# Transposing the attention probabilities of units 0 to 53 by DMA in an eight-core hybrid encoder layer

## What was changed

For units 0 to 53 SyncE issues one transposing DMA of P (128 x 1536, bf16) into PT (128 x 12 x 128); TensorE's twelve transposes and ScalarE's two copies of these units go. Units 54 to 63 keep them. The DMA waits until the unit's P is scaled and until the values of two units earlier have read PT. P loses its padding, so that the four heads lie 384 columns apart: the 385th column of each exponential (the sink) falls on the first column of the next head, and the exponentials of one unit wait for each other. Cut to its core:

```diff
+BY_DMA = 54
 ...
-            if 2 <= n < 66:
+            if BY_DMA + 2 <= n < 66:
                 o.extend([("pt", n - 2, 0), ("pt", n - 2, 1)])
 ...
-        PT = [at(f"PT{i}", Z + (63488, 91808)[i], [128, 3, 512], BF16) for i in range(2)]
+        PT = [at(f"PT{i}", Z + (63488, 91808)[i], [128, 12, 128], BF16) for i in range(2)]
-        P = [at(f"P{i}", Z + 80928 + 3136 * i, [128, 4, 392], BF16) for i in range(2)]
+        P = [at(f"P{i}", Z + 80928 + 3136 * i, [128, 1544], BF16) for i in range(2)]
 ...
+            def transpose_p(t):                                   # on SyncE
+                n = t - LAG - 2
+                if 0 <= n < BY_DMA:
+                    e.wait_ge(pnorm_done, 4 * n + 4)
+                    if n >= 2:
+                        e.wait_ge(pe_unit, unit_value[("pv", n - 2)])
+                    e.dma_start_transpose(out=PT[n % 2][:, :, :], in_=P[n % 2][:, 0:1536]).then_inc(pt_in[n % 2], 16)
 ...
+                transpose_p(t)
                 mix_of_step(t)
 ...
             def values(n):
-                e.wait_ge(pt_done, 2 * n + 2)
+                if n < BY_DMA:
+                    e.wait_ge(pt_in[n % 2], 16 * (n // 2 + 1))
+                else:
+                    e.wait_ge(pt_done, 2 * (n - BY_DMA) + 2)
+                pt = PT[n % 2][:, :, :].rearrange("p (h b) q -> p b h q", b=3)
                 for b in range(3):
-                    ins = e.matmul(pb[:, :], ..., rhs=PT[n % 2][:, b, :], start=(b == 0), stop=(b == 2))
+                    ins = e.matmul(pb[:, :], ..., rhs=pt[:, b, :, :], start=(b == 0), stop=(b == 2))
 ...
             def exps(n):
-                if n >= 2:
+                if 2 <= n < BY_DMA + 2:
+                    e.wait_ge(pt_in[n % 2], 16 * (n // 2))
+                elif n >= 2:
                     e.wait_ge(pe_unit, unit_value[("pt", n - 2, 1)])
                 for hh in range(4):
-                    e.activation(out=P[n % 2][:, hh, 0:385], in_=sc[:, hh, :], func=AF.Exp, ...).then_inc(exp_done, 1)
+                    if hh > 0:
+                        e.wait_ge(exp_done, 4 * n + hh)
+                    e.activation(out=P[n % 2][:, 384 * hh:384 * hh + 385], in_=sc[:, hh, :], func=AF.Exp, ...).then_inc(exp_done, 1)
 ...
-                if 3 <= n < 67:
+                if BY_DMA + 3 <= n < 67:
                     pt_copy(n - 3)
```

More of the change, by code:

```diff
@@ L414, in build_nc @@
         mix_out = [sem(f"mix_out{i}") for i in range(2)]
+        pt_in = [sem(f"pt_in{i}") for i in range(2)]
         hc_in = [sem(f"hc_in{i}") for i in range(2)]
@@ L463, in emptied @@
             if kind == "pt":
-                return pt_done, 2 * a[0] + a[1] + 1
+                return pt_done, 2 * (a[0] - BY_DMA) + a[1] + 1
             if kind == "pv":
@@ L968, in transpose_p @@
                         for b in range(3):
-                            ins = e.transpose(out=pb[:, 256 * b + 128 * i:256 * b + 128 * i + 128], in_=P[n % 2][:, hh, 128 * b:128 * b + 128], identity=identb[:, :])
+                            ins = e.transpose(out=pb[:, 384 * i + 128 * b:384 * i + 128 * b + 128], in_=P[n % 2][:, 384 * hh + 128 * b:384 * hh + 128 * b + 128], identity=identb[:, :])
                     ins.then_inc(pe_unit, 1)
@@ L974, in values @@
                 pb = claim(("pv", n))
-                e.wait_ge(pt_done, 2 * n + 2)
+                if n < BY_DMA:
[3 more added lines that the diff above has]
+                pt = PT[n % 2][:, :, :].rearrange("p (h b) q -> p b h q", b=3)
                 for b in range(3):
-                    ins = e.matmul(pb[:, :], lhsT=vwin[j % 2][:, qb + b, kvh * 128:kvh * 128 + 128], rhs=PT[n % 2][:, b, :], start=(b == 0), stop=(b == 2))
+                    ins = e.matmul(pb[:, :], lhsT=vwin[j % 2][:, qb + b, kvh * 128:kvh * 128 + 128], rhs=pt[:, b, :, :], start=(b == 0), stop=(b == 2))
                 ins.then_inc(pe_unit, 1)
@@ L1137, in exps @@
                 e.wait_ge(nm_done, n + 1)
-                if n >= 2:
+                if 2 <= n < BY_DMA + 2:
+                    e.wait_ge(pt_in[n % 2], 16 * (n // 2))
+                elif n >= 2:
                     e.wait_ge(pe_unit, unit_value[("pt", n - 2, 1)])
                 for hh in range(4):
-                    e.activation(out=P[n % 2][:, hh, 0:385], in_=sc[:, hh, :], func=AF.Exp, bias=nm[n % 2][:, hh:hh + 1], scale=SCALE,
+                    if hh > 0:
+                        e.wait_ge(exp_done, 4 * n + hh)
+                    e.activation(out=P[n % 2][:, 384 * hh:384 * hh + 385], in_=sc[:, hh, :], func=AF.Exp, bias=nm[n % 2][:, hh:hh + 1], scale=SCALE,
                                  accum_out=den[n % 2][:, hh:hh + 1]).then_inc(exp_done, 1)
@@ L1146, in normalise @@
                 for hh in range(4):
-                    e.activation(out=P[n % 2][:, hh, 0:384], in_=P[n % 2][:, hh, 0:384], func=AF.Copy, scale=rden[n % 2][:, hh:hh + 1]).then_inc(pnorm_done, 1)
+                    e.activation(out=P[n % 2][:, 384 * hh:384 * hh + 384], in_=P[n % 2][:, 384 * hh:384 * hh + 384], func=AF.Copy, scale=rden[n % 2][:, hh:hh + 1]).then_inc(pnorm_done, 1)
             def pt_copy(n):
@@ L1153, in pt_copy @@
                         e.wait_ge(pe_unit, unit_value[("pv", n - 2)])
-                    e.activation(out=PT[n % 2][:, :, 256 * g:256 * g + 256],
-                                 in_=banks[bank_of[("pt", n, g)]][:, :].bitcast(BF16)[:, 0:768].rearrange("p (b x) -> p b x", b=3), func=AF.Copy).then_inc(pt_done, 1)
+                    e.activation(out=PT[n % 2][:, 6 * g:6 * g + 6, :],
+                                 in_=banks[bank_of[("pt", n, g)]][:, :].bitcast(BF16)[:, 0:768].rearrange("p (b x) -> p b x", b=6), func=AF.Copy).then_inc(pt_done, 1)
             def squares(j, chunks):
```

## The program it belongs to

```python
def banded_sink_attention(q, k, v, sink):        # window 128, blocks of 128, 4 query heads per kv head
    ...
    s = jnp.einsum("bnqkgd,bnjkd->bnkgqj", qb, kb).astype(jnp.float32) * scale
    s = jnp.where(valid, s, -1e30)
    m = jnp.maximum(jnp.max(s, axis=-1, keepdims=True), sink_f)
    p = jnp.exp(s - m)
    denom = jnp.sum(p, axis=-1, keepdims=True) + jnp.exp(sink_f - m)
    probs = (p / denom).astype(v.dtype)
    o = jnp.einsum("bnkgqj,bnjkd->bnqkgd", probs, vb)
    return o.reshape(B, S, D_ATTN)

attn_out = banded_sink_attention(q, k, v, sink) * jax.nn.silu(a_gate)
mix = jnp.concatenate([conv_out, attn_out], axis=-1) @ w_out
```

## Where the time went without the edit

| | us |
|---|---|
| time, median of 3 runs (lowest to highest) | 2048.26 (2047.2 to 2048.39) |
| the profiled execution: its time / span of its slowest core | 2046.43 / 2044.8 |
| spans of the other cores | 2036.0 to 2042.3 |
| PE busy, whole span | 1987.7 (97%) |
| PE busy, 1250 to 1400 us | 150.00 of 150 |
| ACT busy, 1250 to 1400 us | 130.79 of 150 |
| DVE busy, 1250 to 1400 us | 120.76 of 150 |
| mean DMA share, 1250 to 1400 us | 0.21 |

### Its profile

One profiled execution on the slowest core, in us unless ns is written; L12 is line 12 of the kernel. 1 busy time (PEld: TensorE's weight loads), 2 busy tenths in 40 slices (PEclk: granted clock), 3 DMA queues, 4 the chain that ended last, 5 costly groups with the idle time before them and its releaser, 6 DMA issues.

```text
span 2044.8 us, 33353 instructions; the slowest of 8 cores (2036.0 to 2044.8 us)
## 1 busy us (share of the span) xinstructions
PE 1987.7 (97%) x10752; PEld 978.0 (48%) x10752; DVE 1294.7 (63%) x1871; ACT 980.7 (48%) x1853; POOL 145.9 (7%) x229
## 2 busy tenths in 40 slices
PE   4999999999999999999999999999899999999998
PEld 3554555455545555544445555554444444444443
DVE  3446655666544556668888888788565575566563
ACT  4342343234101111159998888888753344345331
POOL 1100000000231312000000000000000000000000
PEclk9999999999999999999999999999999999999999
DMA  8975674465396785561134211215644443443333
GB/s 211 200 228 189 188 240 147 158 202 184 95 225 174 212 233 197 182 141 52 37 104 99 66 60 55 86 47 132 162 189 161 183 159 129 185 167 142 149 125 139
DMA packets 80791, 308.50 MB, mean 151 GB/s; under 512 B 8304, under 2 KB 41968, under 8 KB 56816
## 3 DMA queue, kind: packets, MB, share of 16 engines
q1 hardware_dynamic: 74864, 268.62, 37.9%
q0 software_dynamic: 5760, 37.75, 10.7%
HBM read 241.46 MB, written 102.50 MB: 168 GB/s over the span
## 4 chain that ended last, share of the span: by engine, by line
PE 92%; DMA 4%; DVE 2%; issue 1%; ACT 1%; DVEq 0%; SPq 0%; POOL 0%; POOLq 0%; ACTq 0%
PE bank L922 54%; PE bank L1023 22%; PE bank L1010 5%; DMA ws<-wsl 2%; PE bank L931 2%; PE bank L969 2%; PE bank L977 2%; PE bank L959 2%; PE bank L950 1%; PE bank L949 1%; PE bank L997 1%; PE bank L998 1%; DMA xinb<-xs 1%; DMA hx_d<-S 1%; DVE mx L1424 1%
## 5 line engine op out<-in xcount | busy, mean ns | idle before, releaser
L922 PE MATMUL bank<-hT,ws 128*128 128x512 bf16 x5376 | 1200.6, 381 | 16.1 <-DMA ws<-wsl 7.8
L922 PEld LDWEIGHTS bank<-hT,ws 128*128 128x128 bf16 x5376 | 523.8, 98 | 632.8 <-issue 28.9
L1130 ACT ACTIVATE th<-bank 128x512 f32<-128x512 f32 x200 | 116.0, 580 | 583.0 <-PE bank L922 568.7
L1023 PE MATMUL bank<-ws,mixC 128*128 128x512 bf16 x1024 | 241.9, 379 | 0.4 <-DVE mixC L1506 0.4
L1023 PE MATMUL bank<-ws,mixM 128*128 128x512 bf16 x1024 | 241.9, 379 | 0.0
L1199 ACT ACTIVATE junk<-r 128x512 bf16<-128x512 f32 x128 | 79.9, 624 | 284.9 <-DVE r L1517 257.7
L1517 DVE TENSOR_TENSOR r<-r,bank 128x512 f32<-128x512 f32 x128 | 86.8, 683 | 128.5 <-PE bank L1023 127.8
L1023 PEld LDWEIGHTS bank<-ws,mixC 128*128 128x128 bf16 x1024 | 100.1, 98 | 121.4 <-issue 0.9
L1023 PEld LDWEIGHTS bank<-ws,mixM 128*128 128x128 bf16 x1024 | 100.2, 98 | 120.8
L1141 ACT ACTIVATE P<-sc,nm 128x385 bf16<-128x385 f32 x256 | 154.8, 609 | 2.6 <-DVE nm L1426 1.0
L1359 DVE STREAM_TRANSPOSE S<-hst 128x512 bf16<-128x512 bf16 (+1 forms) x64 | 153.2, 2393 | 0.8
(11 more groups left out here) (111 smaller groups left out, 1839.4 us busy)
## 6 DMA issues: line engine op xcount, KB each, us to landing
ws<-wsl POOLq DMA_DIRECT2D x32, 1024.0 KB, 15.0
hT<-ht_d SPq DMA_DIRECT2D x16, 2048.0 KB, 12.4
r<-xs SPq DMA_DIRECT2D x32, 1024.0 KB, 4.8
xin<-xs SPq DMA_DIRECT2D x31, 1024.0 KB, 8.1
y<-r SPq DMA_DIRECT2D x31, 1024.0 KB, 3.8
ht_d<-hT SPq DMA_DIRECT2D x8, 2048.0 KB, 6.3
xn_d<-xn SPq DMA_DIRECT2D x24, 512.0 KB, 4.6
xt<-xn_d SPq DMA_DIRECT2D x96, 128.0 KB, 4.1
```

The lines of the kernel that those rows point to most:

```text
L922: ins = e.matmul(pb[:, 0:n], lhsT=w3[:, k, col:col + 128], rhs=src[:, k, t0:t0 + n], start=(k == 0), stop=(k == 15))
L1023: ins = e.matmul(pb[:, :], lhsT=(mixC, mixM)[kh][j % 2][:, k, blk * 128:blk * 128 + 128], rhs=w8[:, k, :], start=(kh == 0 and k == 0), sto ...
L1130: e.activation(out=t[:, 0:n], in_=banks[bank_of[key]][:, c0:c0 + n], func=AF.Tanh, scale=0.5).then_inc(done, 1)
```

## Timing with the edit

Faster: a run takes 1.1% less time than it did.

| | before | changed |
|---|---|---|
| first series: median (lowest to highest), us | 2047.73 (2046.69 to 2048.39) | 2021.55 (2017.33 to 2041.24) |
| first series: ratio, 95% interval | | 0.9892 (0.9848 to 0.9936) |
| second series: median (lowest to highest), us | 2044.55 (2042.19 to 2046.97) | 2015.59 (2014.97 to 2016.17) |
| second series: ratio, 95% interval | | 0.9863 (0.984 to 0.9885) |

The kernel became 26 us faster in the first series, 29 us in the second.

A forecast was written before the change was run, and what follows sets the result against it. The prediction took TensorE to set the pace in the attention wave. Its sum was 2048.3 - 36 (transposes off the path) + about 3 (stalls behind hT loads) = 2015 us, with a range of 2009 to 2062 us.

The forecast's parts named there:

- the step falls from 8.87 to 8.20 us: Attention wave: twelve transposes hold TensorE for 0.67 us of each 8.87 us step; without them about 8.2 us.
- The estimate of 36 us for the whole: Attention wave: time removed from TensorE's path, 54 x 0.67 = 36 us.
- the transposing DMA lands in 5 to 8 us: Transfer of P into PT: landing in 5 to 8 us would keep nearly all of the 36 us.
- The time that a transfer has: From a unit's scaled P to the exponentials that overwrite its buffer: some 10 us.
- The way to a slower kernel: Transposing DMA much slower than plain: at 14 us, step 10.45 us, kernel about 2133; slower by over 0.2%: chance 0.30.
- a load of hT ahead in the queue costs a microsecond or so, about six times: Transposing DMAs queued behind an hT load: a stall of a microsecond or so, about six times; about 3 us summed.
- three waits between the exponentials fit into ScalarE's slack: ScalarE, each unit's exponentials: three short waits should fit into the 1.51 us a step freed by its two copies.

## Afterwards

### Why the prediction came out as it did

The main cause: the attention wave was bound by TensorE, and the change took 0.67 us out of each of 54 steps. With the twelve transposes of these units alone left out and no DMA put in their place, the kernel took 2007.1 and 2007.8 us instead of 2044.55; with ScalarE's copies alone left out it took 2044.06, which is no change. The changed kernel got 26 us of that (2047.73 to 2021.55) in one series and 29 us in the other (2044.55 to 2015.59).

**That the step falls from 8.87 to 8.20 us** held. Away from the stall, from the wave's first thirteen steps and from its last eleven, every step of the changed kernel is 8.20 or 8.21 us on every core. The estimate of 36 us for the whole is what the kernel without the transposes shows: 37 us.

**That the transposing DMA lands in 5 to 8 us** erred to the safe side. Its median was 3.7 us, as long as the plain 384 KB load beside it (3.6 us). The time that a transfer has, put at some 10 us from the longer step of before, was 8.7 to 10.6 us on core 0, from its issue to the exponentials that overwrite its P. The way to a slower kernel, a transfer of 14 us each time, did not come about.

**That a load of hT ahead in the queue costs a microsecond or so, about six times**, was wrong, in its place and in its size; the sum took 3 us for it, where six such stalls would be 6. Behind an hT load the transfer landed in 6.2 to 7.4 us on core 0 (in 3.7 where the load was nearly done), and these steps are 8.20 us like the others, without a stall. The prediction looked for the collision in SyncE's own queue and passed over GpSimd's: two weight loads start together there about a quarter into the wave, once SyncE's store of hc_d has landed. Beside them one transfer took 16.5 us on the core read (15.9 to 17.6 on all eight), over the 10 us that it had. TensorE waited 5.4 us and then worked for some microseconds at the half clock (0.50 granted); the two steps cost 8.3 us more than their 8.20 each. With the second of these loads held back the kernel took 2008.87 us where the changed one beside it took 2015.59. So of the 36 us foreseen the forecast gave back 3 for hT, and the wave gave back about 8 for the weight loads.

The Trainium skill, "DMA: Bandwidth & Descriptors", section "Rules for kernel authors", says that spreading DMAs over SyncE, ScalarE and GpSimd brings no bandwidth, since they run on the same 16 DMA engines and interleave. The trace agrees in that loads on another queue delayed the transfer: 16.5 us beside GpSimd's two loads against 3.7 alone. Why these two delayed it more than a 2 MB load of hT ahead of it in its own queue did (6.2 to 7.4 us) was not tried.

**That three waits between the exponentials fit into ScalarE's slack** held for the DMA's units and missed for the last ten, which keep TensorE's transposes and ScalarE's copies. The exponentials start 0.80 us apart instead of 0.60; with these waits taken out of the last ten units the wave's last stretch fell from between 80.7 and 81.7 us to 79.8, where it was 79.6 before. This is 1 to 2 us.

**What the sum left out on the good side**: the first thirteen steps, which also carry a layer norm on ScalarE and VectorE, fell by 10.6 us instead of 13 x 0.67 = 8.7. Without the transposes alone they fell by 8.2, without the copies alone by 1.2, almost all of it in the very first step. The copies paid there, and nothing in the middle of the wave; what makes up the other 1.2 us is open.

Summed over the wave from the first values to the last, in which 52 of the 54 shorter steps lie: 52 x 0.67 = 35, less 8 for the stall, less 1 to 2 at the end, plus 2 at the beginning, gives 27 to 28; measured 546.49 - 518.95 = 27.5 us. That the second series came out at 2015.59 us, next to the forecast of 2015, is in part luck: its kernel before took 2044.55 us and not the 2048.3 from which the sum starts. The gain was 26 us in one series and 29 in the other, where 33 were forecast.

### What to carry to other kernels

Where one engine is busy for the whole of a stage, price a change by the time that it takes off that engine, and check the replacement against its slack in the schedule, not against the engine's time: a transfer of 3.7 us that has about 9 us to land costs nothing. Then ask of every transfer in the stage, on any queue, whether it can run beside the new one: nearly all of the cost was not in 54 transfers but in the one that met two weight loads. Moving one of these loads some ten steps later gave back 6.7 us.

### What the runs showed of the hardware

A transposing DMA of 128 x 1536 bf16 from SBUF to SBUF landed after 3.7 us in the median and 3.6 us at the least, in 84,672 / 54 = 1,568 packets under 512 B. While one ran alone on core 0 the sixteen DMA engines moved some 207 to 220 GB/s (DMA issues from 1200 to 1206 us, in 40 slices):

```profile
GB/s 0 0 0 0 0 0 0 0 0 0 0 0 0 0 0 0 0 0 0 0 0 0 0 0 0 0 0 0 0 0 0 0 0 79 220 218 215 207 207 210
```

The Trainium skill, "DMA: Bandwidth & Descriptors", section "Latency and other measured facts", gives 261 GB/s for a transposing DMA whose middle dimension is not contiguous, and 350 to 400 for a contiguous one. The rate in these slices is below both, and for this shape the measurement decides.

The collision with the two weight loads has a long tail. In 23 of 24 traces of a core with both loads side by side the transposing DMA landed after 10.6 to 19.7 us; in one it took 51.9, the loads themselves took 48.7 (median of the two) instead of 12 to 16, and over long stretches the core moved only 14 to 60 GB/s with its DMA engines shown as fully busy:

```profile
DMA  9999999999999999999998535457999999930009
GB/s 264 337 459 255 154 373 92 49 18 14 23 19 15 40 24 14 21 28 32 38 41 20 25 36 45 55 60 74 109 99 143 131 118 96 95 87 0 9 0 179
```

This row covers 1050 to 1120 us of that core in 40 slices. Why that one was so much longer than the others was not tried, and stays open.
